# Input scale folded into head 0's k, q and z weights, shift added later; x transposed token tile by token tile

### What does this kernel compute?

```python
def ada_modulation(cond, w_mod, b_mod):
    m = jax.nn.silu(cond) @ w_mod + b_mod
    return jnp.split(m, 3, axis=-1)
...
sh_x, sc_x, gt_x = ada_modulation(c[:, None, :], w_mod[l], b_mod[l])
hx = rms_norm(x, norm_g[l]) * (1.0 + sc_x) + sh_x          # (2048, 1024) on a core
hc = rms_norm(ctx, norm_g[l]) * (1.0 + sc_c) + sh_c        # (256, 1024)
px = split_columns(hx @ w_in[l])   # q, k, v, z_a (4 heads of 256), u, v_g, z_b, g_a, g_b
qh, kh = axial_rope(qh), axial_rope(kh)
ret_f = retention_scan(qh, kh, vh, lg_f, state_f, True)
ret_b = retention_scan(qh[:, :, ::-1], kh[:, :, ::-1], vh[:, :, ::-1], lg_b, state_b, False)[:, :, ::-1]
y_a = head_group_norm(ret_f + ret_b, ret_norm_g).astype(dtype) * jax.nn.silu(z_a)
y_b = chunk_spatial_gating(u, v_g, mlp_ln_g, mlp_ln_b, mlp_ws, mlp_bs) * jax.nn.silu(z_b)
merged = jax.nn.sigmoid(g_a) * (y_a @ w_proj_a) + jax.nn.sigmoid(g_b) * (y_b @ w_proj_b)
x = x + gt_x * (merged @ w_out)
return rms_norm(x, final_norm_g)
```

### What does the change do?

Head 0's k and q weights and its z weights are multiplied by the scale, a feature tile at a time (`wkq`, `wz`), and the projections of token blocks 0 and 1 read `xnT`, the transposed x without scale and shift. The shift's part of the sum is a column for each projection (`pe_bias`, 48 one-column matmuls), added when the rotary product is taken or the SiLU is. The modulation pieces are regrouped: the first four hold the scales of all eight feature tiles, the next four the shifts. `hxT` of blocks 0 and 1 is written from `xnT` when the shifts are there, and only v and later heads read it. The z projection of blocks 0 and 1 moves into the start; q of blocks 2 and 3, with their rotary products, moves out of it into the backward scan.

```diff
+    qk_order = raw_units + [(0, 2, "k"), (0, 3, "k"), (0, 2, "q"), (0, 3, "q")] + qk_units[8:]
...
+    def pe_xtk(pe, t):
...
+        pe.wait_ge(xb_done.sem, xb_done[t])
+        for kt in range(8):
+            last = pe.transpose(psb(t)[:, kt * 128:(kt + 1) * 128], xb[t][:, kt * 128:(kt + 1) * 128], ident[:])
         last.then_inc(xtk_done.sem, 1)
...
     def pe_first(pe, kt):
 
-        src = hxd_done if kt in hx_dve[0] else hxa_done
-        pe.wait_ge(src.sem, src[0, kt])
-        if kt < 7:
-            pe_xtk(pe, kt + 1)
+        pe.wait_ge(ab_done.sem, ab_done["weights", kt // 2])
         for b, s in ((0, "k"), (0, "q"), (1, "k")):
             w = 1 if s == "k" else 0
-            if kt == 0 and b == 0:
-                pe.wait_ge(d_wh[w].sem, d_wh[w][0])
             for half in range(2):
-                last = pe.matmul(ps[pair_bank(0, b, s) + half][:], wh[:, w, kt, half * 128:(half + 1) * 128],
-                                 hxT[:, kt, b * 512:(b + 1) * 512], start=(kt == 0), stop=(kt == 7))
+                last = pe.matmul(ps[pair_bank(0, b, s) + half][:], wkq[:, w, kt, half * 128:(half + 1) * 128],
+                                 xnT[:, kt, b * 512:(b + 1) * 512], start=(kt == 0), stop=(kt == 7))
             if kt == 7:
                 last.then_inc(qk_mm.sem, 1)
+        pe.matmul(ps[6][:], wkq[:, 0, kt, 0:128], xnT[:, kt, 512:1024], start=(kt == 0), stop=(kt == 7))
...
+    def pe_bias(pe):
+
+        pe.wait_ge(ab_done.sem, ab_done["shift", 7])
+        for i in range(6):
+            w, half = (1, 0, 3)[i // 2], i % 2
+            last = group(pe, ps[7][:, 32 + i:33 + i],
+                         [(wh[:, w, kt, half * 128:(half + 1) * 128], bcb[:, kt:kt + 1]) for kt in range(8)])
+        last.then_inc(mod_mm.sem, 1)
...
     def pe_start(pe):
+        for t in range(8):
+            pe_xtk(pe, t)
         pe_mod(pe, 0)
-        pe_xtk(pe, 0)
-        for kt in range(8):
-            if kt < 7:
-                pe_mod(pe, kt + 1)
-            pe_first(pe, kt)
-        pe_pair0(pe, 1, "q")
+        pe_first(pe, 0)
+        for j in range(1, 4):
+            pe_mod(pe, j)
+            pe_first(pe, 2 * j - 1)
+            pe_first(pe, 2 * j)
+        pe_first(pe, 7)
+        pe_q1(pe)
+        pe_zraw(pe, 0)
+        pe_mod(pe, 4)
+        pe_zraw(pe, 1)
+        pe_mod(pe, 5)
+        pe_zraw(pe, 2)
+        pe_zraw(pe, 3)
+        pe_mod(pe, 6)
+        pe_mod(pe, 7)
+        pe_bias(pe)
         pe_v0(pe, 0)
-        pe_xtr(pe, 2, 0)
-        pe_v0(pe, 1)
-        pe_xtr(pe, 2, 1)
-        pe_pair0(pe, 2, "k")
-        pe_pair0(pe, 2, "q")
+        pe_v0(pe, 1, [0])
+        for t in range(8, 12):
+            pe_xtr(pe, t)
+        pe_v0(pe, 1, [1])
+        pe_k0(pe, 2)
         pe_v0(pe, 2, [0])
...
-        pe_pair0(pe, 3, "k")
-        pe_pair0(pe, 3, "q")
+        pe_k0(pe, 3)
...
+    def dve_scale(dve, j):
...
+        for kt in (2 * j, 2 * j + 1):
+            last = dve.tensor_scalar(out=wkq[:, :, kt, :], in0=wh[:, 0:2, kt, :], scalar1=acol[:, 0, kt:kt + 1],
+                                     scalar2=None, op0=ALU.mult)
+        last.then_inc(ab_done.sem, 1)
...
+    def dve_shift(dve, j):
...
+        for kt in (2 * j - 8, 2 * j - 7):
+            last = dve.tensor_scalar(out=hxT[:, kt, 0:1024], in0=xnT[:, kt, :], scalar1=acol[:, 0, kt:kt + 1],
+                                     scalar2=bcol[:, 0, kt:kt + 1], op0=ALU.mult, op1=ALU.add)
+        last.then_inc(ab_done.sem, 1)
...
     def dve_start(dve):
...
         dve_rope(dve, 0, 0, "k")
         dve_rope(dve, 0, 1, "k")
-        for t in range(8, 12):
-            dve_xb(dve, t)
-        dve_rope(dve, 0, 0, "q")
-        dve_rope(dve, 0, 1, "q")
+        dve_xb(dve, 8)
+        dve_xb(dve, 9)
+        dve_rope_half(dve, 0, 0, "q", 0)
+        dve_xb(dve, 10)
+        dve_xb(dve, 11)
+        dve_hx(dve, 2, 0)
         dve_hx(dve, 2, 1)
...
     def dve_back(dve, h):
...
+            if h == 0 and c in (15, 14):
+                dve_rope_half(dve, 0, 2, "q", 15 - c)
+            if h == 0 and c in (10, 9):
+                dve_rope_half(dve, 0, 3, "q", 10 - c)
...
     def pool_start(pool):
...
-        pool.wait_ge(d_xs[2].sem, d_xs[2][2])
-        pool_wm(pool, 0)
+        pool.wait_ge(d_xs[4].sem, d_xs[4][4])
         pool_wh(pool, 0, 1)
         pool_wh(pool, 0, 0)
-        for j in range(1, 8):
+        for j in range(4):
+            pool_wm(pool, j)
+        pool_wh(pool, 0, 3)
+        for j in range(4, 8):
             pool_wm(pool, j)
         pool_wh(pool, 0, 2)
...
     def sp_start(sp):
...
-        sp.wait_ge(mod_mm.sem, mod_mm[5])
+        sp.wait_ge(d_wm[7].sem, d_wm[7][7])
         for t in range(8, 18):
             sp_x(sp, t)
...
-    pairs = [(8 + j, j) for j in range(8)] + [(16 + 2 * j, 17 + 2 * j) for j in range(4)]
+    pairs = ([(8 + 2 * j, 9 + 2 * j) for j in range(4)] + [(2 * j, 2 * j + 1) for j in range(4)]
+             + [(16 + 2 * j, 17 + 2 * j) for j in range(4)])
```

More of the change, by code:

```diff
@@ L155, in build @@
     xs += [m.take(f"xs{i}", [128, D], F32) for i in range(4, 8)]
+    xs.append(xs_last)
+    zst = Cursor(nc, misc_at + 15360).take("zst", [128, 4, 512], F32)
+    m = Cursor(nc, rtmp_at)
+    wm = [m.take(f"wm{i}", [128, 2, 8, 128], BF16) for i in range(4)] * 2
     m = Cursor(nc, ring_at)
-    wm = [m.take(f"wm{i}", [128, 2, 8, 128], BF16) for i in range(4, 8)]
-    m = Cursor(nc, tb_at)
-    wm = [m.take(f"wm{i}", [128, 2, 8, 128], BF16) for i in range(4)] + wm
+    raw = [m.take(f"raw{i}", [128, 2, 512], F32) for i in range(4)]
+    m = Cursor(nc, ring_at + 3 * 8192)
+    wkq = m.take("wkq", [128, 2, 8, 256], BF16)
+    wz = m.take("wz", [128, 8, 256], BF16)
+    xnT = Cursor(nc, tb_at).take("xnT", [128, 8, 1024], BF16)
     m = Cursor(nc, ya_at + 8192)
@@ L241, in build @@
     d_colv = ev("d_colv", [0], 16)
-    d_xs = [ev(f"d_xs{i}", [t for t in tiles if t % 8 == i], 16) for i in range(8)]
+    d_xs = [ev(f"d_xs{i}", [t for t in tiles if x_slot[t] == i], 16) for i in range(9)]
     d_wm = [ev(f"d_wm{j}", [j], 16) for j in range(12)]
@@ L272, in build @@
     sq_done = ev("sq_done", tiles)
-    ln_done = ev("ln_done", tiles)
-    rstd_done = ev("rstd_done", tiles)
+    ln_done = ev("ln_done", x_stats)
+    rstd_done = ev("rstd_done", x_stats)
     xb_done = ev("xb_done", tiles)
     xtk_done = ev("xtk_done", range(8))
+    xn_done = ev("xn_done", range(8))
     xtr_done = ev("xtr_done", [(b, p) for b in (2, 3, 4) for p in range(2)])
     rope_set = ev("rope_set", blocks)
[L279 to L282, removed]
+    mod_mm = ev("mod_mm", [0, 1, 2, 3, 4, 5, 6, 7, "bias", 8, 9, 10, 11])
+    ab_done = ev("ab_done", [(w, j) for j in range(4) for w in ("scale", "weights")] + ["wz"]
+                 + [(w, j) for j in range(4, 8) for w in ("shift", "rows")] + ["bias", 8, 9, 10, 11])
+    raw_out = ev("raw_out", range(12))
+    hxd_done = ev("hxd_done", [(b, kt) for b in (2, 3, 4) for kt in hx_dve[b]])
+    hxa_done = ev("hxa_done", [(b, kt) for b in (2, 3, 4) for kt in range(8) if kt not in hx_dve[b]])
     t8_done = ev("t8_done", range(2))
@@ L378, in mix_bank @@
         return (2, 3, 6, 7)[n % 4]
-    def pe_xtk(pe, kt):
-        if kt == 0:
+    def pe_xtk(pe, t):
+        if t == 0:
             pe.wait_ge(ident_set.sem, ident_set[0])
[L385 to L388, removed]
+        pe.wait_ge(xb_done.sem, xb_done[t])
+        for kt in range(8):
+            last = pe.transpose(psb(t)[:, kt * 128:(kt + 1) * 128], xb[t][:, kt * 128:(kt + 1) * 128], ident[:])
         last.then_inc(xtk_done.sem, 1)
@@ L397, in pe_hx, with pe_xtr @@
         pe.wait_ge(hxa_done.sem, hxa_done[b, 4 * p + 3])
[L399 to L415, removed]
+    def pe_xtr(pe, t):
+        b = t // 4
+        if t == 8:
+            pe.wait_ge(raw_out.sem, raw_out[11])
+            pe.wait_ge(ab_done.sem, ab_done["bias"])
+        elif t in (12, 16):
+            pe_hx(pe, b - 1, 0)
+            pe_hx(pe, b - 1, 1)
+        pe.wait_ge(xb_done.sem, xb_done[t])
+        for kt in range(8):
             bank, at = xtr_bank(b, kt)
[L417 to L420, removed]
+            at += t % 4 * 128
+            tr = pe.transpose(psb(bank)[:, at:at + 128], xb[t % 8][:, kt * 128:(kt + 1) * 128], ident[:])
+            if kt % 4 == 3 and t in (11, 15, 17):
+                tr.then_inc(xtr_done.sem, 1)
     def pe_mod(pe, j):
@@ L425, in pe_mod @@
             pe.wait_ge(sc_done.sem, sc_done[0])
+            pe.wait_ge(xn_done.sem, xn_done[7])
         pe.wait_ge(d_wm[j].sem, d_wm[j][j])
-        if 1 <= j < 8:
-            pe.wait_ge(ab_done.sem, ab_done[j - 1])
+        if 1 <= j <= 4:
+            pe.wait_ge(ab_done.sem, ab_done["scale", j - 1])
+        elif 5 <= j < 8:
+            pe.wait_ge(ab_done.sem, ab_done["shift", j - 1])
         elif j >= 10:
@@ L450, in pe_first, with pe_q1, pe_zraw @@
             if kt == 7:
                 last.then_inc(qk_mm.sem, 1)
-    def pe_pair0(pe, b, s):
-        bank = pair_bank(0, b, s)
```

(198 more changed lines are left out.)

143 lines of the change are left out of this document (76 added, 67 removed).

### What did one profiled run look like?

How to read it: one execution, slowest core, us unless ns; L and a number is a source line. 1 busy time by engine, 2 the same in 40 slices (tenths; PEclk the granted TensorE clock), 3 DMA queues, 4 the chain that set the end, 5 groups by cost and what they waited for, 6 DMA issues and landing times.

```text
span 822.1 us, 14784 instructions; the slowest of 8 cores (818.7 to 822.1 us)
## 1 busy us (share of the span) xinstructions
PE 772.1 (94%) x4555; PEld 424.8 (52%) x4640; DVE 440.6 (54%) x747; ACT 413.0 (50%) x891; POOL 324.8 (40%) x415
## 2 busy tenths in 40 slices
PE   0488999999999999999999999999999999999997
PEld 0345656775766666655544445544444444444443
DVE  2247767787877879754524659951111111111676
ACT  6487576778667776876536663321111111111444
POOL 5024425842763467056613366524243412211000
PEclk9999999999999999999999999999999999999999
DMA  8999572225214312751057041001334122210596
GB/s 222 171 228 180 93 118 49 40 41 102 40 28 86 70 27 47 123 103 26 16 103 180 1 69 35 1 26 41 89 78 103 60 42 51 52 52 1 185 300 231
DMA packets 50075, 72.11 MB, mean 88 GB/s; under 512 B 36560, under 2 KB 36688, under 8 KB 48592
## 3 DMA queue, kind: packets, MB, share of 16 engines
q0 software_dynamic: 5760, 29.62, 20.9%
q1 hardware_dynamic: 44096, 41.29, 18.9%
q10 hardware_dynamic: 144, 0.26, 0.1%
HBM read 84.00 MB, written 8.40 MB: 112 GB/s over the span
## 4 chain that ended last, share of the span: by engine, by line
PE 88%; DMA 6%; ACT 2%; issue 1%; DVE 1%; POOL 1%; SPq 0%; ACTq 0%; DVEq 0%; POOLq 0%
PE ps L357 60%; PE ps L527 10%; PE ps L668 7%; PE ps L570 7%; DMA sb_wm<-wm 4%; DMA sb_xs<-x 3%; PE ps L587 2%; PE ps L634 2%; PE ps L757 1%; PE ps L469 1%; ACT sb_junk L807 1%; PE ps L418 0%; DVE sb_xb L1137 0%; POOL sb_wm L1474 0%; DVE sb_rtmp L1190 0%
## 5 line engine op out<-in xcount | busy, mean ns | idle before, releaser
L1434 DVE TENSOR_TENSOR sb_sga<-ps,sb_sga 128x512 f32<-128x512 f32 x32 | 22.1, 692 | 178.0 <-ACT sb_sgb L1098 178.0
L357 PE MATMUL ps<-sb_hxT,sb_w4s 128*128 128x512 bf16 x502 | 115.0, 379 | 0.5
L1097 ACT ACTIVATE sb_sga<-ps 128x512 f32<-128x512 f32 x32 | 19.1, 597 | 179.2 <-PE ps L357 179.2
L1633 POOL TENSOR_TENSOR sb_mT<-sb_sga,sb_sgb 128x512 bf16<-128x512 f32 x32 | 40.4, 1262 | 158.1 <-DVE sb_sgb L1435 158.1
L527 PE MATMUL ps<-sb_hxT,sb_wh 128*128 128x512 bf16 x361 | 86.6, 379 | 0.8
L357 PEld LDWEIGHTS ps<-sb_hxT,sb_w4s 128*128 128x128 bf16 x512 | 50.0, 98 | 60.2
L1498 POOL TENSOR_TENSOR sb_qfb<-sb_q,sb_qdec 128x256 bf16<-128x256 bf16 x64 | 43.0, 672 | 79.0 <-DVE sb_kS L1228 57.9
L1484 POOL TENSOR_TENSOR sb_k<-sb_rtmp 128x512 bf16<-128x512 f32 x32 | 41.3, 1309 | 82.6 <-DVE sb_rtmp L1190 82.6
L570 PE MATMUL ps<-sb_hxT,sb_wh 128*128 128x512 bf16 x246 | 62.2, 379 | 0.5
L357 PE MATMUL ps<-sb_wh,sb_hxT 128*128 128x256 bf16 x512 | 61.6, 275 | 0.4
L357 PE MATMUL ps<-sb_yaT,sb_w4s 128*128 128x512 bf16 x251 | 59.9, 379 | 0.3
(11 more groups left out here) (164 smaller groups left out, 1427.3 us busy)
## 6 DMA issues: line engine op xcount, KB each, us to landing
sb_xs<-x SPq DMA_DIRECT2D x32, 512.0 KB, 7.8
sb_wh<-wh POOLq DMA_DIRECT2D x16, 512.0 KB, 9.5
sb_w4s<-w POOLq DMA_DIRECT2D x8, 1024.0 KB, 9.5
y<-sb_xs SPq DMA_DIRECT2D x15, 512.0 KB, 3.8
sb_wm<-wm POOLq DMA_DIRECT2D x12, 512.0 KB, 20.0
sb_wst<-wout SPq DMA_DIRECT2D x8, 512.0 KB, 7.0
sb_wU<-wB POOLq DMA_DIRECT2D x1, 2048.0 KB, 16.6
sb_wV<-wB POOLq DMA_DIRECT2D x1, 2048.0 KB, 15.4
```

Of the source, the lines that this page charges most:

```text
L357: last = pe.matmul(out, l, r, start=(i == 0), stop=(i == len(pairs) - 1))
L1633: pool.tensor_tensor(out=mT[:, dtile, tb * 512:(tb + 1) * 512], in0=sga[n % 2][:], in1=sgb[n % 2][:], op=ALU.add).then_inc(m_done.sem, 1)
```

### What were the times without the change?

| what | value |
|---|---|
| median of 3 runs | 823.47 us (822.31 to 975.31) |
| profiled execution | 823.87 us, span 822.1 us on the slowest core (818.7 to 822.1) |
| PE busy | 772.1 us, 94% of the span |
| DVE / ACT / POOL busy | 440.6 / 413.0 / 324.8 us |
| chain that ended last, by engine | PE 88%, DMA 6%, ACT 2%, DVE 1%, POOL 1%, issue 1% |
| its two DMA entries | `sb_wm<-wm` 4%, `sb_xs<-x` 3% |
| PE in 40 slices | 0488999999999999999999999999999999999997 |

### What was predicted before the run?

Bounds: the weights' DMA until about 52 us, TensorE and VectorE alternating to 102.22, then TensorE nearly full. 4.7 us gained before the scan less 3.5 lost in it is about 1 to 2 us: 821.5 us, range 816 to 828.

### What happened to the run time?

The kernel now needs 3.0% more time.

| | before | changed |
|---|---|---|
| median | 822.89 us | 847.92 us (846.79 to 848.39) |
| ratio, with its 95% interval | 1 | 1.0305 [1.0285, 1.0326] |
| span of the slowest core | 822.1 us | 846.5 us |
| PE busy | 772.1 us (94%) | 784.2 us (93%) |
| DVE / ACT / POOL busy | 440.6 / 413.0 / 324.8 us | 456.3 / 411.7 / 328.7 us |

The changed kernel is 25.0 us slower. The page of the changed kernel first: busy time, the clock and PE in 40 slices (21.2 us each), and the chain that ended last.

The account below looks back on a forecast made before the run.

Parts of the forecast that it names:

- everything outside the start and the scan's rotary halves unchanged: The rest of the program, beyond the start and the rotary halves in the scan: taken as unchanged, with no cost.
- The start of the scan: End of the stretch after v: the scan was to begin near 97.5 us, 4.7 us early.
- The rise of v's start: Start: z weights ahead of the last four pieces, last one landing near 55; v at about 60, 1 us later.
- VectorE's path behind it: Before the scan: six rotary units and ten scaled tiles, 16.4 plus 7.5 us; some 29 with evictions, 35 with waits.
- The cost in the scan: Scan: four rotary halves (1.37 us each) between VectorE's state updates, about 1 us each, 3 to 4 us together.
- VectorE's slack of 0.35 us: Scan: a state update takes 0.75 us with about 0.35 us of slack, so each half costs about 1 us.
- The gain that was expected: Start: four z groups (32 matmuls of 512 columns) run under the DMA limit, worth 7.6 us at most.
- its way to the other side: Between 60 us and the scan: VectorE's queue the only limit, nothing won, the scan's loss stays; about 828 us.

### Why was the prediction wrong?

The prediction was 821.5 us, a small gain; the kernel took 847.92, against 822.89 before.

**The main cause, which the sum didn't have.** The prediction called everything outside the start and the scan's rotary halves unchanged; that is the step that failed first, a term put at nothing. The change also moved weight loads in GpSimd's queue: the last four modulation pieces are now all issued right behind the rotary addition of k block 3, the same event that releases the two DMA transposes of that block, and the scan can't take its first step without them. These two transposes landed in 2.5 us before, and the chain shows 22.35 us for the later of them after; TensorE stood 14.04 us ahead of the first scan step. With the loads held back until the transposes had landed, they took 2.5 us again and the kernel 1.45% more than before [1.21, 1.7] instead of 3.05%: some 13 of the 25 us, give or take 3 by the two intervals. With nothing but two of the loads moved in the kernel before, that kernel became 18 us slower (838.97 against 820.85 us), with a transpose time of 24.53 us on its slowest core. So the cause is shown, and that it is worth about half of the loss.

**How so few bytes take so long.** The transposes move 0.26 MB in 1088 packets, 68 for each of 16 DMA engines. In the changed kernel's trace they alternate with those of the loads: from 112 to 124 us 553 packets of the one queue passed and 554 of the other. What the transposes wait for is then the load packets that come between theirs. While the later transpose was in flight, 846 load packets passed (53 on an engine) in the changed kernel's 22.35 us, and in the kernel before with two loads moved 1008 (63) in the 24.53 us of its slowest core and 406 (25) in the 10.09 us of its fastest, where the loads left a gap. The loads' share of the DMA engines' time in these stretches gives 0.35 to 0.36 us for a load packet, so an estimate from these rows is 53 x 0.36 = 19 us, 63 x 0.35 = 22 us and 25 x 0.35 = 9 us for the loads alone; the transposes' own packets add about 2 us each time. The Trainium skill, "DMA: Bandwidth & Descriptors", section "Queues, rings and completion order", says that each DMA engine goes round the queues that have work, a packet at a time. The trace agrees in its 553 and 554 packets. No run here varied the size or number of the packets.

**The start of the scan: forecast 97.5 us, measured 109.72.** The rise of v's start was about right (60 forecast, 61.35 measured, 59.17 before). The term that was mis-sized is VectorE's path behind it: 24 rotary products and ten scaled x tiles were put at 16.4 and 7.5 us, and the rows of the changed kernel add up to 20.4 and 11.3. The forecast priced each rotary product at 0.684 us, from a row in which one operand lies in PSUM. In the changed kernel the products of blocks 0 and 1 read both operands from SBUF, and while GpSimd adds, such a product took 1.75 us instead of 0.74; two k units took 8.3 us where eight products at the old pace take 4.8. x tiles 8 to 11 are scaled behind them, and TensorE waits for those. With GpSimd's additions cut to 16 columns every product took 0.75 us, the two units 5.3, and the kernel was 4.4 us faster than with the loads held back alone. The Trainium skill, "SBUF — State Buffer", section "Who interferes with whom", has the rule: a VectorE operation with both inputs in SBUF and a GpSimd operation that reads SBUF exclude each other; one with at most one SBUF input doesn't contend with GpSimd, outside the 2-port modes. The trace agrees for the products: those from PSUM kept 0.68 us beside GpSimd's additions, as in these rows of the kernel before.

```profile
68.07 0.68 DVE L1189 TENSOR_TENSOR sb_rtmp<-ps,sb_rope 128x512 f32<-128x512 f32 x1
```
```profile
67.10 4.96 POOL L1484 TENSOR_TENSOR sb_q<-sb_rtmp 128x512 bf16<-128x512 f32 x4 [5.13 <-DVE sb_rtmp L1190]
```

One tensor in SBUF is no safeguard, though. The scaling of an x tile reads only one, and a pair of tiles, one of them beside an addition, took 2.41 to 2.54 us in both kernels; a pair with no addition beside it took 1.42 us in the changed one. The forecast had 0.75 us for each of the ten. The rest of the lateness wasn't isolated. TensorE's granted clock between 55 and 102.2 us was 0.82, against 0.96 before, with more waits of TensorE in between; 48 v matmuls took 6.99 us where the pace of 16 in 1.91 us makes about 5.4. Loading the x tiles earlier brought nothing that can be measured, and scaling them ahead of the rotary units as well made the kernel 2.7 us slower than the early loads alone.

**The cost in the scan: forecast 3 to 4 us, measured 1.4.** The four rotary halves between VectorE's state updates were priced too dear. With the loads held back until the transposes had landed, the scan took 16.23 us against 14.80. TensorE waited 0.61 us in it for a state update, which is the forecast's mechanism, and 0.44 us for a rotary product, which isn't. No run took the halves out of the scan, so that they are the whole of the 1.4 us is argued. A half delays the next update by 0.8 us (1.86 us from one update to the next instead of 1.09), but the slack of the steps takes much of that back before TensorE is reached; the forecast took each delay once through VectorE's slack of 0.35 us and added the four up. In the changed kernel itself the scan took 17.49 us, since its first steps ran at the lower clock after the 14 us wait (granted clock 0.74 between 125 and 140 us): four filling matmuls in 1.91 us instead of 1.03.

**The gain that was expected is not to be found.** The four z groups do run in the start, and the four q groups do run in the scan; TensorE had less to do between v and the scan. But this stretch was held by VectorE, ScalarE and the transposes in turn, so less matmul work made more waiting: from 55 to 102.2 us TensorE was busy 34.8 of 47.2 us, against 42.3 before. The prediction named this as its way to the other side, nothing won before the scan because VectorE's queue is the only limit, at 828 us; with the loads held back the kernel took 832.5 to 833.4 us. What is left after the collision and the whole additions are taken out, 828.3 us against 821.2, is still slower. Of that 7 us the scan's 1.4 is measured; how the others divide between the later start of v, the lower clock and the chain of tiles stays open.

### What carries over to other kernels?

When a change reorders an engine's queue, list every transfer that this queue issues and look what is in flight at its new place; keep a short transfer of many small packets that something waits for apart from bulk loads that nobody needs yet. Before pricing an operation with a row of the old kernel, check that its operands lie in the same memory and which neighbour engine runs beside it. Taking work off an engine gains only where that engine is the limit: look at what ends its waits in the stretch first.

### What did the runs show that was not expected?

- Two DMA transposes, 0.26 MB together: 2.5 us alone, 22.35 and 24.53 us beside weight loads. Moving two load issues by one place in a queue cost 18 us of 821.
- That collision didn't strike all cores alike: in the kernel before with the loads moved, the cores' spans ran from 820.3 to 837.6 us. On the fastest, 559 of the 1088 transposing packets passed within 1.2 us in which the loads left a gap.
- GpSimd's addition slows too: 1.64 us beside products with both operands in SBUF, 1.26 us alone.
- VectorE's scaling of two x tiles, with one tensor operand, took 2.41 us beside an addition of GpSimd and 1.42 alone; its rewrite of two `hxT` tiles took 3.00 us beside GpSimd's zeroing and 1.00 alone.
